# A rearranged first block and 512-column products in the first feed-forward layer

### What does this kernel compute?

```python
h = concatenate([meta, x])                                  # 272 x 1024
hn = rms_norm(h, g1); q, k, v, cx, cb, cc = split(hn @ w_in)   # 6 x 512 columns
# 4 heads, each with two halves of 64 (rope on q and k):
p_i = softmax(q_i @ k_i.T / 8)                              # i = 0, 1
attn = rms_norm((p_0 - lam * p_1) @ v) * 0.8
conv = cb * depthwise_conv3(cc * cx)
h = h + concatenate([attn, conv]) @ w_out
hs = rms_norm(h, g2)
aff = softmax(hs @ w_router)                                # 16 experts
g, idx = top_k(aff.T, 34)                                   # each expert takes 34 rows
h = h + scatter_add(g * ((silu(xg @ w_gate) * (xg @ w_up)) @ w_down))
x = rms_norm(h, gf)[16:]                                    # 256 x 1024

x = x + merged_branches(x) @ w_out_2                        # second block
h2 = rms_norm(x, g)
x = x + square(relu(h2 @ w_ff1)) @ w_ff2                    # 1024 -> 4096 -> 1024
```

### Which lines change?

1. x is loaded first, then the identity, the meta rows and the vectors; the first weight piece waits for both tiles of x.
2. The score products read the two halves of `qT` and `kT` as they lie, 64 rows of the array each; `qz` and its zeros are gone.
3. The V product and the output product of the meta rows go in four column groups of 32 where they went in two of 64; the four parts are added afterwards.
4. The output product of the meta rows comes before that of the second row tile, and norms, transposes and router products follow the new order.
5. In the first feed-forward layer the high part of the weights meets both parts of the rows in one product of 512 columns, and the low part adds 256 columns to the left half. ScalarE copies the right half, VectorE adds the left one, and one operation makes relu and square.

Left out below are the buffers of `qT` and `O2`, the copies that read the meta rows' parts, and the order of GpSimd's work, which follows that of VectorE.

```diff
--- before.py
+++ after.py
...
@@ -289,6 +289,7 @@
         self.wp_hi, self.wp_lo = [wp[:, w, 0, :] for w in range(WR)], [wp[:, w, 1, :] for w in range(WR)]
         hr = sb("hr", ring0 + WR * 2048, 4096, F32R).rearrange("p (q c) -> p q c", q=2)
         self.hT = [hr[:, q, :].rearrange("p (k c) -> p k c", k=8) for q in range(2)]
+        self.hT2 = hr.rearrange("p q (k c) -> p k q c", k=8)
         self.BH = hr.rearrange("p q (j c) -> p q j c", j=2)
         raw0 = ring0 + WR * 2048 + 4096
         self.raw_over = (raw0 - ring0) // 2048
@@ -452,10 +453,11 @@
                 ins = e.matmul(PS[0:n, b, :], m.hnT[:, k, c0:c0 + n], m.ring[4 + k // 4][:, (k % 4) * 512:(k % 4) * 512 + 512],
                                start=(k == 0), stop=(k == 7))
         else:
-            for k in range(4):
-                for g in range(2):
-                    ins = e.matmul(PS[64 * g:64 * g + n, b, :], m.hnT[:, 4 * g + k, c0:c0 + n],
-                                   m.ring[4 + g][:, k * 512:k * 512 + 512], start=(k == 0), stop=(k == 3))
+            for k in range(2):
+                for g in range(4):
+                    o = (2 * (g % 2) + k) * 512
+                    ins = e.matmul(PS[32 * g:32 * g + n, b, :], m.hnT[:, 2 * g + k, c0:c0 + n],
+                                   m.ring[4 + g // 2][:, o:o + 512], start=(k == 0), stop=(k == 1), tile_position=(0, 32 * g))
         ins.then_inc(*mark("pe_proj", "in", "V", ti))
         if ti == 0:
             rotate(7)
@@ -469,8 +471,8 @@
             if u == 0 and i == 0:
                 for h_ in range(8):
                     pe.wait_ge(*at("kq", h_))
-                pe.wait_ge(*at("qz zero"))
-            e.matmul(PS[0:n, b, 0:L], m.qz[:, h, i, c0:c0 + n], m.kT[:, h, :], start=True, stop=True).then_inc(*mark("pe_attn", "in", "s", u, i))
+            rows = slice(64 * i, 64 * i + 64)
+            e.matmul(PS[0:n, b, 0:L], m.qT[rows, h, c0:c0 + n], m.kT[rows, h, :], start=True, stop=True).then_inc(*mark("pe_attn", "in", "s", u, i))
 
     def turn_probs(u):
         ti, h = divmod(u, 4)
@@ -543,19 +545,23 @@
     out_tile(0, 0, 0)
     out_tile(0, 1, 1)
     turn_out(2)
-    out_tile(1, 0, 2)
-    out_tile(1, 1, 3)
-    turn_normed(0, 6, 7)
+
+
     c0, n = TT[2]
     b = room(5, "wo2")
     pe.wait_ge(*at("out", "oT", 2))
-    for c in range(8):
-        for db in range(2):
-            w = m.ring[ring_turn(12 + c // 2)[0]]
-            o = (c % 2) * 1024 + db * 512
-            ins = e.matmul(PS[64 * db:64 * db + n, b, :], m.mixT[:, c, c0:c0 + n], w[:, o:o + 512], start=(c == 0), stop=(c == 7))
+    for c in range(4):
+        for g in range(4):
+            ch, db = 4 * (g % 2) + c, g // 2
+            w = m.ring[ring_turn(12 + ch // 2)[0]]
+            o = (ch % 2) * 1024 + db * 512
+            ins = e.matmul(PS[32 * g:32 * g + n, b, :], m.mixT[:, ch, c0:c0 + n], w[:, o:o + 512], start=(c == 0), stop=(c == 3),
+                           tile_position=(0, 32 * g))
     ins.then_inc(*mark("pe_out", "in", "wo2"))
-    turn_normed(1, 0, 1)
+    turn_normed(0, 6, 7)
+    out_tile(1, 0, 2)
+    out_tile(1, 1, 3)
+    turn_normed(2, 0, 1)
 
     def logits(ti, bank):
         c0, n = TT[ti]
@@ -567,9 +573,9 @@
         ins.then_inc(*mark("pe_out", "in", "lg", ti))
 
     logits(0, 4)
-    logits(1, 5)
-    turn_normed(2, 2, 3)
-    logits(2, 6)
+    logits(2, 5)
+    turn_normed(1, 2, 3)
+    logits(1, 6)
     b = room(7, "affT")
     for ti, (c0, n) in enumerate(TT):
         pe.wait_ge(*at("aff", ti))
@@ -702,6 +708,19 @@
         v = [x.rearrange("p (k c) -> p k c", k=8) for x in piece(n)]
         b = room(next(rot), *tile)
         return tile3(b, 8, lambda q, k: v[q][:, k, :], lambda q, k: m.hT[q][:, k, :])
+
+    def tile_sides(n, *tile):
+
+
+        hi, lo = (x.rearrange("p (k c) -> p k c", k=8) for x in piece(n))
+        b = room(next(rot), *tile)
+        for k in range(8):
+            if k > 0:
+                e.matmul(PS[:, b, 0:256], lo[:, k, :], m.hT[0][:, k, :], start=False, stop=False)
+            ins = e.matmul(PS[:, b, :], hi[:, k, :], m.hT2[:, k, :, :], start=(k == 0), stop=(k == 7))
+            if k == 0:
+                e.matmul(PS[:, b, 0:256], lo[:, 0, :], m.hT[0][:, 0, :], start=False, stop=False)
+        return ins
 
     turn_two(m.XB, "h1")
     normed("h1")
@@ -1046,7 +1065,7 @@
     turn_two(m.XB2, "h2")
     normed("h2")
     for i in range(32):
-        tile_hT(P_FF1 + i, "ff1", i).then_inc(*mark("pe_ff", "in", "ff1", i))
+        tile_sides(P_FF1 + i, "ff1", i).then_inc(*mark("pe_ff", "in", "ff1", i))
     for i in range(32):
         w = piece(P_FF2 + i)
         pe.wait_ge(*at("ff hi", i))
@@ -1060,11 +1079,11 @@
     PS, H = m.PS, m.H
 
 
-    e.dma_start(m.cst[:, 0:256], t["cst"][:, 0:256]).then_inc(*mark("ld_ident", "ident", by=16))
-    e.dma_start(m.vec[:, 0:NVEC], t["vec"]).then_inc(*mark("ld_vec", "vec", by=16))
     e.dma_start(H[:, 0, :], t["x"][:, 0, :]).then_inc(*mark("ld_x0", "x", 0, by=16))
     e.dma_start(H[:, 1, :], t["x"][:, 1, :]).then_inc(*mark("ld_x1", "x", 1, by=16))
+    e.dma_start(m.cst[:, 0:256], t["cst"][:, 0:256]).then_inc(*mark("ld_ident", "ident", by=16))
     e.dma_start(H[0:NM, 2, :], t["meta"]).then_inc(*mark("ld_x2", "x", 2, by=16))
+    e.dma_start(m.vec[:, 0:NVEC], t["vec"]).then_inc(*mark("ld_vec", "vec", by=16))
     e.dma_start(m.cst[:, 256:], t["cst"][:, 256:]).then_inc(*mark("ld_cst", "rotm", by=16))
     e.dma_start(m.gbc, t["gbc"][0]).then_inc(*mark("ld_gbc", "gbc", 0, by=16))
 
...
@@ -1146,31 +1165,34 @@
         act.wait_ge(*at("in", "o", 2))
         e.copy(m.XNp[0][:, ti, :], m.XN[:, ti, :]).then_inc(*mark("act_out", "xn hi", ti))
 
-    for ti in range(2):
-        act.wait_ge(*at("out", "wo", ti, 0))
-        act.wait_ge(*at("out", "wo", ti, 1))
-        act.wait_ge(*at("cos"))
-        square(ti)
-        if ti == 0:
-            normed_hi(0)
-        if ti == 1:
-            b = banks.of("hnT2", 0, 0)
-            act.wait_ge(*at("in", "hnT2", 0, 0))
-            e.copy(m.hnT[:, 0:4, 16:144], PS[:, b, :].rearrange("p (k c) -> p k c", k=4)).then_inc(*mark("act_out", "out", "hnT2", 0, 0))
-            normed_hi(1)
-    b = banks.of("wo2")
-    act.wait_ge(*at("in", "wo2"))
-    act.wait_ge(*at("o sums", 2))
-    e.copy(m.O2[0:NM, :], PS[64:64 + NM, b, :]).then_inc(*mark("act_out", "wo2 half"))
-    act.wait_ge(*at("out", "wo2"))
-    square(2)
-    for ti in (1, 2):
+    def normed_turned(ti):
         c0, n = TT[ti]
         b = banks.of("hnT2", ti, 0)
         act.wait_ge(*at("in", "hnT2", ti, 0))
         src = PS[:, b, :].rearrange("p (k c) -> p k c", k=4)[:, :, 0:n]
         e.copy(m.hnT[:, 0:4, c0:c0 + n], src).then_inc(*mark("act_out", "out", "hnT2", ti, 0))
-    for ti, (c0, n) in enumerate(TT):
+
+    act.wait_ge(*at("out", "wo", 0, 0))
+    act.wait_ge(*at("out", "wo", 0, 1))
+    act.wait_ge(*at("cos"))
+    square(0)
+    normed_hi(0)
+    b = banks.of("wo2")
+    act.wait_ge(*at("in", "wo2"))
+    act.wait_ge(*at("o sums", 2))
+    for g in range(1, 4):
+        e.copy(m.O2[0:NM, g - 1, :], PS[32 * g:32 * g + NM, b, :]).then_inc(*mark("act_out", "wo2 quarter", g))
+    normed_turned(0)
+    act.wait_ge(*at("meta rows"))
+    square(2)
+    act.wait_ge(*at("out", "wo", 1, 0))
+    act.wait_ge(*at("out", "wo", 1, 1))
+    square(1)
+    normed_turned(2)
+    normed_hi(1)
+    normed_turned(1)
+    for ti in (0, 2, 1):
+        c0, n = TT[ti]
         b = banks.of("lg", ti)
         act.wait_ge(*at("logit max", ti))
         e.activation(m.lg[0:n, ti, :], PS[0:n, b, 0:16], ACT.Exp, bias=m.rt[0:n, 4 * ti:4 * ti + 1], scale=1.0,
@@ -1488,10 +1510,12 @@
         hi(P_FF1 + i + 3)
         act.wait_ge(*at("in", "ff1", i))
         if i >= 8:
-            act.wait_ge(*at("squared", i - 8))
+            act.wait_ge(*at("ff lo", i - 8))
         else:
             act.wait_ge(*now("act_norm2"))
-        e.activation(m.RL[:, i % 8, 0, :], PS[:, banks.of("ff1", i), 0:256], ACT.Relu).then_inc(*mark("act_ff", "out", "ff1", i))
+            act.wait_ge(*at("h2 lo", 1, 0))
+            act.wait_ge(*at("h2 lo", 1, 1))
+        e.copy(m.RL[:, i % 8, 0, :], PS[:, banks.of("ff1", i), 256:512]).then_inc(*mark("act_ff", "ff right", i))
         if i > 0:
             hidden_hi(i - 1)
     hidden_hi(31)
@@ -1583,14 +1607,16 @@
         if which == 0:
             e.tensor_tensor(m.kT[:, h, :], m.t1[:, j, :], m.t2[:, j, :], ALU.add).then_inc(*mark("dve_rope", "kq", n))
         else:
-            e.tensor_tensor(m.qz[0:64, h, 0, :], m.t1[0:64, j, :], m.t2[0:64, j, :], ALU.add).then_inc(*mark("dve_rope", "q half", n))
-            e.tensor_tensor(m.qz[64:128, h, 1, :], m.t1[64:128, j, :], m.t2[64:128, j, :], ALU.add).then_inc(*mark("dve_rope", "kq", n))
+            e.tensor_tensor(m.qT[:, h, :], m.t1[:, j, :], m.t2[:, j, :], ALU.add).then_inc(*mark("dve_rope", "kq", n))
 
     for n in range(8):
         rotated(n)
-    dve.wait_ge(*at("V half"))
+    dve.wait_ge(*at("V quarter"))
```

(71 more changed lines are left out.)

### What did one profiled run look like?

The page is one execution under the profiler, slowest core; times in us unless marked ns, Lnnn a source line. Parts: engine busy times, 40 slices in busy tenths (PEclk is TensorE's granted clock), DMA queues, the critical chain, the costliest instruction groups (busy, mean ns, idle before and its releaser), DMA issues.

```text
span 1825.3 us, 18760 instructions
## 1 busy us (share of the span) xinstructions
PE 1553.6 (85%) x7885; PEld 895.9 (49%) x7885; DVE 556.9 (31%) x950; ACT 364.5 (20%) x660; POOL 135.4 (7%) x139
## 2 busy tenths in 40 slices
PE   6999799787877887878788778699798979989999
PEld 5674433222221222222222222297687779969987
DVE  2343400100100101001001010296774564766643
ACT  1221110000000000000000000255132345445542
POOL 1000000000000000000000000001331160420000
PEclk9999799999999999999999999899798989989999
DMA  9321599999999999999999999553221324545554
GB/s 368 122 71 45 184 415 415 416 418 415 416 417 418 415 415 416 419 415 415 416 419 415 415 416 419 234 165 127 81 104 55 106 78 149 165 144 165 182 193 146
DMA packets 99667, 511.51 MB, mean 280 GB/s; under 512 B 9520, under 2 KB 9776, under 8 KB 64640
## 3 DMA queue, kind: packets, MB, share of 16 engines
q1 hardware_dynamic: 97744, 504.68, 70.5%
q10 hardware_dynamic: 1616, 3.93, 0.6%
q0 software_dynamic: 224, 1.70, 0.3%
HBM read 509.23 MB, written 1.05 MB: 280 GB/s over the span
## 4 chain that ended last, share of the span: by engine, by line
PE 47%; DMA 40%; DVE 7%; ACT 3%; POOL 2%; issue 1%; SPq 0%; ACTq 0%; DVEq 0%; POOLq 0%
DMA sb_ring<-in_w_up 22%; DMA sb_ring<-in_w_gate 17%; PE PS L697 14%; PE PS L1032 6%; PE PS L616 4%; PE PS L654 4%; PE PS L429 4%; PE PS L720 3%; PE PS L633 2%; PE PS L530 2%; PE PS L793 2%; DMA sb_ring<-in_w_down 1%; PE PS L452 1%; DVE sb_wp L1804 1%; PE PS L640 1%
## 5 line engine op out<-in xcount | busy, mean ns | idle before, releaser
L616 PE MATMUL PS<-sb_ring,sb_XG 128*64 128x512 f32 x2048 | 491.2, 604 | 127.1 <-DMA sb_ring<-in_w_up 64.9
L616 PEld LDWEIGHTS PS<-sb_ring,sb_XG 128*64 128x64 f32 x2048 | 128.4, 136 | 484.7 <-DMA sb_ring<-in_w_up 163.8
L697 PE MATMUL PS<-sb_hr,sb_wp 128*128 128x256 f32 x2208 | 284.1, 292 | 11.4 <-ACT sb_wp L1215 5.4
L697 PEld LDWEIGHTS PS<-sb_hr,sb_wp 128*128 128x128 f32 x2208 | 278.7, 200 | 15.5 <-issue 12.0
L1782 DVE TENSOR_TENSOR sb_Hh<-sb_SL,PS 128x512 f32<-128x512 f32 x32 | 20.5, 683 | 832.1 <-PE PS L616 832.1
L654 PE MATMUL PS<-sb_ring,sb_HT 128*64 128x512 f32 x1024 | 234.4, 607 | 30.0 <-DMA sb_ring<-in_w_down 15.5
L1804 DVE TENSOR_TENSOR sb_wp<-sb_raw,sb_wp 128x1024 fp32r<-128x1024 f32 x160 | 202.1, 1266 | 110.7 <-ACT sb_wp L1215 110.6
L1215 ACT CAST sb_wp<-sb_raw 128x1024 fp32r<-128x1024 f32 x160 | 167.0, 1045 | 128.6 <-PE PS L1032 56.7
L654 PEld LDWEIGHTS PS<-sb_ring,sb_HT 128*64 128x64 f32 x1024 | 80.2, 139 | 173.9 <-issue 109.1
L1192 ACT ACTIVATE sb_SL<-PS 128x512 f32<-128x512 f32 x32 | 17.4, 595 | 538.1 <-PE PS L616 538.1
L1032 PE MATMUL PS<-sb_wp,sb_fh 128*128 128x512 f32 x384 | 87.2, 389 | 0.0
(11 more groups left out here) (382 smaller groups left out, 1133.3 us busy)
## 6 DMA issues: line engine op xcount, KB each, us to landing
sb_ring<-in_w_gate SPq DMA_DIRECT2D x128, 1024.0 KB, 24.6
sb_ring<-in_w_up SPq DMA_DIRECT2D x128, 1024.0 KB, 25.6
sb_ring<-in_w_down SPq DMA_DIRECT2D x128, 1024.0 KB, 21.0
sb_raw<-in_w SPq DMA_DIRECT2D x160, 512.0 KB, 3.4
sb_ring<-in_w_in SPq DMA_DIRECT2D x12, 1024.0 KB, 13.6
sb_ring<-in_w_out SPq DMA_DIRECT2D x4, 1024.0 KB, 8.1
sb_KW<-in_kw POOLq DMA_DIRECT2D x1, 1403.0 KB, 6.5
sb_H<-in_x ACTq DMA_DIRECT2D x2, 512.0 KB, 8.5
```

The source lines that it names most:

```text
L616: ins = e.matmul(PS[64 * g:64 * g + 64, b, :], m.XG[:, k, r0:r0 + 64], m.ring[s][:, (2 * g + q) * 512:(2 * g + q) * 512 + 512], start=(k = ...
L697: ins = e.matmul(PS[:, b, 0:256], lhs(p1, k), rhs(p2, k), start=(k == 0 and q == 0), stop=(k == K - 1 and q == 2))
```

### How long did it take before?

| | us |
|---|---|
| median of 3 runs | 1824.14 (1821.77 to 1826.08) |
| the profiled execution | 1827.12, span 1825.3, mean granted clock 0.966 |
| TensorE busy | 1553.6 (85%) |
| VectorE busy | 556.9 (31%) |
| ScalarE busy | 364.5 (20%) |
| read from HBM | 509.23 MB, 280 GB/s over the span |

### Did it help?

Run time stayed within half a per cent, down by 0.46%.

The changed kernel took 1815.42 us (median of 5 runs, 1813.18 to 1817.68) against 1824.14 us (also 5 runs): a ratio of 0.9954, with a 95% interval of 0.9939 to 0.9969. It is faster by about 8.7 us where 20.3 were forecast. The profiled execution took 1817.68 us, with a span of 1815.6 us and a mean granted clock of 0.966, as before.

A forecast was written before the change was run, and what follows sets the result against it. TensorE was taken to bound the kernel where the change acts, with early savings passing whole through the expert stage. Terms 4 + 4.3 + 0.3 + 7 + 4.7 = 20.3 took 1824.1 to 1803.8, rounded to 1804 us, range 1798 to 1811.

The forecast's parts named there:

- the scores: Attention score products: two array halves overlap, saving 0.46 us in each of twelve units, 5.5 us, counted as 4.3.
- the reordered rows: Output projection through router: meta rows in four column groups, ahead of the second row tile; 3.5 + 3.5 = 7 us less.
- Earlier x: Kernel start: x issued first, weights held back, lands at an estimated 5.5 us instead of 9.60; 4 us less.
- Scores and V product: Attention: overlapping score halves save 4.3 us; halved meta-row V product, nearly all eaten by two VectorE additions, saves 0.3.
- Output product and router: Meta rows' output product in four column groups saves 3.5 us of 7.00; shorter chain behind saves 3.5; together 7.
- the second 3.5 us: Behind the last output product: only one tile's chain remains, about 9.5 us instead of 13.0 to the routing weights' transpose.
- First feed-forward layer: Products of 512 and 256 columns replace 768 of 256: 94.84 to 89.7 us, 5 less, counted as 4.7.
- The price after: First feed-forward layer, changed: 256 x 227 + 256 x 123.5 ns = 89.7 us; TensorE 2.8 us per tile.
- the price before: First feed-forward layer, unchanged: 768 products of 256 columns take 94.84 us, 123.5 ns each.
- the feared reversal: Feed-forward: VectorE needs 3.3 us per tile, not 2.8, costing 16; halves, groups not overlapping too, about 1830 us; slower 0.015.

### Why was the prediction wrong?

The change made the kernel faster, as forecast, but by 8.7 us (0.46%, 95% interval 0.31 to 0.61%) and not by 20.3. Three terms of the sum were far too large: the scores, the reordered rows and the first feed-forward layer.

**Main cause.** About half of the gain is the earlier start. What was saved is 4.2 to 4.7 us at the start, 3.0 us in output product and router, and 2.5 to 2.8 us in the first feed-forward layer. What is missing against the forecast is 4 us each from the score products and from the reordered rows, and 2 us from the feed-forward layer. In attention this is the price of switching TensorE between the split and the full array (2.4 us) and more time at the half clock than before (1.5 us); in the router the half clock (1.9 us), the order on VectorE and a wait of 0.6 us; in the feed-forward layer a mean price that mixed two clocks (2 us).

**Earlier x: forecast 4 us, measured 3.9 at the first product.** With the old order of the loads put back alone the first projection product started at 18.38 instead of 14.46 us; the kernel took 1819.35 us against 1815.42, and the 95% intervals of the two ratios to before overlap (0.9957 to 0.9986 and 0.9939 to 0.9969). Not forecast: another 0.8 us came from the zeros that GpSimd no longer writes, which had stretched an operation of VectorE from 0.74 to 1.57 us. How much of the start arrives behind the first 32 products is partly luck: they begin at half the later pace (453 ns for 229), and in five profiles with the same start they took 7.57 to 10.41 us, longest in the changed kernel's own.

**Scores and V product: forecast 4.6 us, measured 0.4.** The step that failed took half of 0.92 us for gained in every unit that TensorE bounds. The halves overlap: making each pair twice added 0.46 us per unit, the time of one product. But in the units of the two row tiles TensorE switches to the split array and back, and each switch leaves about 0.1 us of stop and 0.1 us of weight load in the open, 0.4 us in all, so a unit went from 5.92 to 5.86 us. Only in the units of the 16 meta rows, where the padded pair and the product behind it already took 0.3 us longer than elsewhere, did the pair fall from 1.02 to 0.56 us with nothing lost behind it. Over the nine units on the chain that is 1.8 us where 4.3 were forecast; the V product of the meta rows gave 0.2.

The clock took 1.5 us of this back, a term that the forecast did not have. Behind the waits for the softmax chain products ran at the half clock for a while; that cost 3.3 us before and 4.8 us after. Over this stretch the clock was granted at 0.94 in all five profiles with one pair of halves and at 0.98 with the scores on the full array, and there the stretch was 85.1 instead of 86.5 us. With the full-array scores put back alone the kernel took 1812.61 us (ratio to before 0.9947, interval 0.9927 to 0.9967), no slower than with the halves. Why the clock was lower with one pair of halves is open: full-array scores have two profiles, 0.96 and 0.98, and with each pair made twice, which splits the array just as often, it was 0.98.

**Output product and router: forecast 7 us, measured 3.0.** Four column groups halved the product of the meta rows, 7.00 to 3.63 us, as forecast. It gave back about 0.6 us, as TensorE now stands idle for 0.63 us until the turned rows of this tile are there. The step that failed was the second 3.5 us, the chain of only one tile left behind the last product, put at 9.5 us; it took 12.9 against 13.2 before. 1.9 us of this is the clock: the stretch ran at 0.64, most of it at 1.2 GHz, and with six extra products between the router products it ran at 1.00 (2.4 GHz), and the chain took 11.0 us. The other 1.5 us is put down to order on VectorE: at the full clock three softmaxes and the low part of the rows still follow one another there; no run changed that order. What the new order of the rows did give is cover. With the old order put back alone, column groups kept, the kernel took 1819.62 us, and the stretch from the last value product to the transposed routing weights 49.8 us, 3.5 more than with the new order and 0.5 more than before the change: three copies and four additions then stood open for 4.5 us.

**First feed-forward layer: forecast 4.7 us, measured 2.5 to 2.8.** The price after was right: 2.8 us per tile. The step that failed is the price before, a mean, 94.84 us over 768 products, 123.5 ns each; it held about 6 us at the half clock, where a product took 213 ns, and only 120 ns behind it. That start is in both kernels, so setting the mean against a price at the full clock counted it as saved. With this layer put back alone it took 95.1 instead of 92.3 us; the kernel's time, 1816.95 us, does not resolve it. VectorE kept up, busy 43 of 50 us, so the feared reversal did not come.

The runs of one kernel spread by 4.5 us (1813.18 to 1817.68), and the quicker ones show the higher mean clock, 0.971 to 0.966. Differences of 2 us were therefore read from stretches of the trace and not from medians.

### What carries over to other kernels?

A split of the array pays by the run of products made in it, not by the product: price the entry and the exit, and group such products, since a lone pair between products with 128-column weights gave back 0.40 of 0.46 us here, while one with 16-column weights kept it all. Before a mean time per product is set against another, cut off the part at the half clock, or the two prices come from different clocks. And when a chain of short operations is left behind the last dense product, price its products at 1.2 GHz and each engine's queue in its order; splitting a product into parts that must be added pays only where something hides the additions.

### What did the runs show of the hardware?

- Entering and leaving the half-array mode cost about 0.2 us each with weights of 128 columns; inside it two products of 64 rows start 6 to 7 ns apart and a further pair costs 0.46 us. With weights of 16 columns the padded full-array pair took 1.02 us instead of 0.92 and the product of 128-column weights behind it 3.86 us instead of 3.67, and there the halves cost nothing more: 0.56 and 3.87 us.
- A GpSimd fill of 64x1088 float32 held an operation of VectorE with a single tensor input: 1.57 instead of 0.74 us. The Trainium skill, in GPSIMD Engine Reference, section 1 (Specifications), says that GpSimd shares its SBUF interfaces with VectorE, with contention for instructions in a 2-port mode or with two SBUF inputs. The trace agrees that the two contend, by these 0.83 us; in which mode the operation ran no row shows.
- The clock went to 0.50 at 187.5 us, in the middle of transposes, router products and waits that began at 184.0 us; with six products of 272 columns among them it stayed at 1.00 until 195 us (one profile).
- At clock 1.00, products of 256 columns followed each other every 120 ns and products of 512 every 227 ns. Weight loads were busy all of the time in the first case (50.00 of 50 us) and 43.57 us with the wide ones mixed in.
